# Paged sample attention merged into the tile loop of the even layer's output projection

### What does this kernel compute?

```
z = einsum('bqhd,bkhd->bhqk', q, k) / sqrt(64) + bias
log_keep = where(mask, log_sigmoid(-z), 0)
suffix = cumsum(log_keep, axis=3, reverse=True) - log_keep
a = where(mask, exp(log_sigmoid(z) + suffix), 0)
sb = einsum('bhqk,bkhd->bqhd', a, v)
y = h + (concat([pool_y, sb]) * silu(gate)) @ w_out
```

### Which lines change?

Stage S is taken out and its work is put into C. o_all goes as well: B copies each half of o to o_sb and stores it to a scratch tensor oT_even (256 KB each), and C loads a tile's part (o_in, 256 KB) with its mix.

C has 68 positions: 4 before the tile loop and four in each of the tiles 0 to 15. At each, PE does a quarter of a projection (only in a tile) and then the sample work of that position: four key pages turned, one of each sequence, through two banks C_ps_k, the page group before scored, or four value pages summed. Scores have the four strips in the inner loop. The chain (sigmoids, scan, product) goes by chunks of 512 keys, one in each position. Keys and values share one ring of eight pages. The projection keeps four banks, of which two (C_ps_t) serve for the turned mix and for the turned rows alike. x is loaded into h1 itself. ACT's queue issues the constants. The loops of C are written out.

The diff, cut to its core:

```diff
-            for pr in range(1, PAIRS):
+            for pr in range(PAIRS):
                 for c in range(CHUNKS):
-                    chunk(pr, c)
+                    half = pr * CHUNKS + c
+                    if half < 2:
+                        chunk(1, half)
+                    sp.wait_ge(s_o, half + 1)
+                    sp.dma_start(io["oT_even"][:, pr, c * CW_:(c + 1) * CW_], o_sb[:, half % 2, :]).then_inc(s_oo[half % 2], 16)
+                    if c == CHUNKS - 1 and pr + 1 < PAIRS:
+                        chunk(pr + 1, 2)
+                        chunk(pr + 1, 3)
+                        if pr + 2 < PAIRS:
+                            chunk(pr + 2, 0)
+                            chunk(pr + 2, 1)
+            for i in range(2):
+                sp.wait_ge(s_oo[i], 16 * (PAIRS * CHUNKS // 2))
...
-                    dve.tensor_copy(o_all[:, pr, (t + 1 - KB) * P:(t + 1) * P],
-                                    p_o[(pr * CHUNKS + t // KB) % 2][:, :]).then_inc(s_o, 1)
+                    half = pr * CHUNKS + t // KB
+                    if half >= 2:
+                        dve.wait_ge(s_oo[half % 2], 16 * (half // 2))
+                    dve.tensor_copy(o_sb[:, half % 2, :], p_o[half % 2][:, :]).then_inc(s_o, 1)
...
+def stage_c(nc, io, cat):
...
-                            for q in range(4):
-                                mm = pe.matmul(p_z[NS * bb:NS * bb + NS, j * P:(j + 1) * P], qz[:, bb, q, :],
-                                               kpT[:, k % 2, q, :], start=(q == 0), stop=(q == 3))
-                            mm.then_inc(s_sc, 1)
...
+        PRE = 4
+        CHUNKS = [(PAST, NK)] + [(c * W0, (c + 1) * W0) for c in range(PAST // W0 - 1, -1, -1)]
+        NCH = len(CHUNKS)
+        positions = range(-PRE, 4 * NT)
+
+        def k_group(pos):
+            return pos + PRE if pos + PRE < KG else None
+
+        def v_group(pos):
+            n = pos + PRE - KG - 1
+            return n if 0 <= n < KG else None
+
+        def scored(pos):
+            n = pos + PRE - 1
+            return n if 0 <= n < KG else None
+
+        def chain(pos):
+            for g in range(GROUPS):
+                c = pos + PRE - (g + 1) * NPG - 1
+                if 0 <= c < NCH:
+                    return g, c
+            return None
+
...
+                eng.wait_ge(s_av, n - KG * GB + 1 + (1 if n >= (KG + NPG) * GB else 0))
+
+        def load_page(eng, n):
+            grp, bb = n // GB % KG, n % GB
+            g, j = grp // NPG, grp % NPG
+            cache = "cache_k" if n < KG * GB else "cache_v"
+            if cache == "cache_v":
+                j = NPG - 1 - j
+            if n >= RING:
+                page_read(eng, n - RING)
+            at = (g * GB + bb) * NPG + j
+            phys = eng.value_load(table[0:1, at:at + 1], min_val=0, max_val=n_phys - 1)
+            eng.dma_start(pg[:, n % RING, :], io[cache][0, bass.ds(phys, 1), :, :, :].rearrange("o p h d -> p (o h d)")).then_inc(
+                s_page[n % RING], 16)
...
+        def group_after(pos):
+            n = k_group(pos)
+            if n is None and v_group(pos) is not None:
+                n = KG + v_group(pos)
+            return None if n is None else n + RING // GB
...
+            def load_mix(t):
+                sp.dma_start(mix[:, t % 2, :], io["mixgate"][t, :, :]).then_inc(s_mix_in[t % 2], 16)
+                if t < NT:
+                    sp.dma_start(o_in[:, t % 2, :, :], io["oT_even"][:, :, t * P:(t + 1) * P]).then_inc(s_o_in[t % 2], 16)
...
+            def store_xT(t):
                 sp.wait_ge(s_xr, t * 2 + 2)
...
+                sp.dma_start(io["xT"][:, :, t * P:(t + 1) * P], xT[:, :, :]).then_inc(s_xo, 16)
...
+            def store_h1(t):
+                sp.wait_ge(s_h, t * 2 + 2)
+                sp.dma_start(io["h1"][t, :, :], h1[:, t % 2, :]).then_inc(s_ho[t % 2], 16)
+
+            def next_x(t):
+                sp.wait_ge(s_ho[t % 2], 16 * (t // 2 + 1))
+                sp.wait_ge(s_xn, t + 1)
+                load_x(t + 2)
...
+            def load_w(k):
                 if k >= 2:
                     sp.wait_ge(s_wlo, k - 1)
                 sp.dma_start(w_raw[:, k % 2, :], io["w_out_even"][0, k * P:(k + 1) * P, :]).then_inc(s_w[k % 2], 16)
...
+            for pos in positions:
+                t = pos // 4
+                if pos < 0:
+                    for k in range(2 * (pos + PRE) + 2, min(KC, 2 * (pos + PRE) + 4)):
+                        load_w(k)
+                    if pos == -PRE:
+                        load_mix(1)
+                    if pos == -1:
+                        for n in range(2):
+                            sp.wait_ge(s_wlo, KC - 1 + n)
+                            load_x(n)
+                if group_after(pos) is not None:
+                    load_group(sp, group_after(pos), 0)
+                if pos >= 0 and pos % 4 == 0 and t + 2 <= NT:
+                    if t + 1 < NT:
+                        sp.wait_ge(s_mlo, 2 * t + 2)
                     sp.wait_ge(s_mt, t + 1)
-                    settle(sp, s_sp)
-                    load_mix(t + 2, slot)
-                sp.wait_ge(s_h, t * 2 + 2)
...
-            post(NT)
+                    load_mix(t + 2)
+                if pos >= 0 and pos % 4 == 3:
+                    store_h1(t)
+                    if t >= 1:
+                        store_xT(t - 1)
+                        if t + 1 <= NT:
+                            next_x(t - 1)
...
+            def turn_mix(t):
+                pe.wait_ge(s_mix_in[t % 2], 16 * (t // 2 + 1))
+                if t > 0:
+                    pe.wait_ge(s_mlo, 2 * t)
+                if t == NT:
...
+                elif t >= 3:
+                    pe.wait_ge(s_xr, 2 * (t - 2))
+                for k in range(KC):
+                    mm = pe.transpose(p_t[k // 4][:, k % 4 * P:(k % 4 + 1) * P], mix[:, t % 2, k * P:(k + 1) * P], ident[:, :])
+                mm.then_inc(s_mt, 1)
...
+            def turn_xn(t):
                 pe.wait_ge(s_xn, t + 1)
-                at_least(pe, s_xr, t * 2)
+                pe.wait_ge(s_mlo, 2 * min(t + 3, NT) if t < NT - 1 else 2 * (NT + 1))
+                if t > 0:
+                    pe.wait_ge(s_xr, 2 * t)
                 for k in range(KC):
...
+            def turn_bank(name):
+                u = use_of[name]
+                bank = p_k[u % 2]
+                if u >= 2:
+                    pe.wait_ge(s_ev[u % 2], u // 2)
+                if name[0] == "k":
+                    n = name[1] * GB + name[2]
+                    pe.wait_ge(s_page[n % RING], 16 * (n // RING + 1))
+                    for q in range(4):
+                        mm = pe.transpose(bank[:, q * P:(q + 1) * P], pg[:, n % RING, q * P:(q + 1) * P], ident[:, :])
...
+                for bb in range(GB):
+                    copied(pe, ("k", grp, bb))
+                if j % 4 == 0 and grp > 0:
+                    pe.wait_ge(s_zev, grp // 4)
+                    if j == 0:
+                        pe.wait_ge(s_zn, g)
+                for q in range(4):
+                    for bb in range(GB):
+                        mm = pe.matmul(p_z[NS * bb:NS * bb + NS, j % 4 * P:(j % 4 + 1) * P], qz[:, g, bb, q, :],
+                                       kpT[:, grp % 2, bb, q, :], start=(q == 0), stop=(q == 3), skip_group_check=True)
+                mm.then_inc(s_sc, 1)
...
+                for bb in range(GB):
+                    n = KG * GB + grp * GB + bb
+                    pe.wait_ge(s_page[n % RING], 16 * (n // RING + 1))
+                    pe.matmul(p_o[NS * bb:NS * bb + NS, :], aT[:, g, j, NS * bb:NS * bb + NS], pg[:, n % RING, :],
+                              start=(j == NPG - 1), stop=False, skip_group_check=True).then_inc(s_av, 1)
+                if j == 0:
...
+            def sample_work(pos):
+                names = uses_at(pos)
+                for name in names[0:2]:
+                    turn_bank(name)
+                if scored(pos) is not None:
+                    score(scored(pos))
+                if v_group(pos) is not None:
+                    sum_values(v_group(pos))
+                for name in names[2:]:
+                    turn_bank(name)
...
+            for t in range(NT):
+                if t < NT - 1:
+                    turn_mix(t + 1)
+                for i in range(4):
+                    project(t, i // 2, range(KC // 2 * (i % 2), KC // 2 * (i % 2 + 1)))
+                    sample_work(4 * t + i)
+                if t > 0:
+                    turn_xn(t - 1)
...
+            turn_mix(NT)
+            for n in range(2):
+                project(NT, n, range(KC))
+            turn_xn(NT - 1)
+            turn_xn(NT)
 
...
+            def x_out(t):
                 act.wait_ge(s_ht, t + 1)
...
                 for n in range(2):
...
+                    act.activation(xT[:, 4 * n:4 * n + 4, :], p_t[n][:, :].rearrange("p (k i) -> p k i", k=4),
                                    ACT.Copy).then_inc(s_xr, 1)
...
```

(85 more changed lines are left out.)

573 lines of the change are left out of this document (262 added, 311 removed).

### Where does the old version spend its time?

The page is one execution under the profiler, slowest core; times in us unless marked ns, Lnnn a source line. Parts: engine busy times, 40 slices in busy tenths (PEclk is TensorE's granted clock), DMA queues, the critical chain, the costliest instruction groups (busy, mean ns, idle before and its releaser), DMA issues. The chain is left out here.

```text
span 3578.1 us, 56273 instructions
## 1 busy us (share of the span) xinstructions
PE 3209.0 (90%) x20296; PEld 2750.2 (77%) x20296; DVE 1566.3 (44%) x2396; ACT 1249.2 (35%) x2919; POOL 898.1 (25%) x1226
## 2 busy tenths in 40 slices
PE   7999699959999896968979999999966999995799
PEld 5888488848878672727869999999946999994487
DVE  2111233448888721213226555553115677664322
ACT  3212222239999720213323111111124556551100
POOL 0000023326666512110000000000016667653000
PEclk9999799979999998988989999999977999996799
DMA  4111333362231156564443222222114444433343
GB/s 133 56 50 37 116 100 114 107 163 62 46 72 37 31 166 219 163 213 159 161 156 108 66 64 69 72 72 87 64 59 107 123 122 122 118 93 78 119 141 122
DMA packets 374315, 372.73 MB, mean 104 GB/s; under 512 B 81799, under 2 KB 292112, under 8 KB 370003
## 3 DMA queue, kind: packets, MB, share of 16 engines
q1 hardware_dynamic: 362591, 335.01, 31.7%
q0 software_dynamic: 10240, 33.56, 2.9%
q10 hardware_dynamic: 1296, 1.71, 0.2%
HBM read 257.65 MB, written 112.74 MB: 104 GB/s over the span
## 5 line engine op out<-in xcount | busy, mean ns | idle before, releaser
L1578 PE MATMUL D_ps_y<-D_xT_hi,D_w_hi 128*128 128x416 f32 x1280 | 453.0, 354 | 9.4 <-DVE D_xT_lo L1714 9.4
L1579 PE MATMUL D_ps_y<-D_xT_lo,D_w_hi 128*128 128x416 f32 x1280 | 449.1, 351 | 0.0
L1580 PE MATMUL D_ps_y<-D_xT_hi,D_w_lo 128*128 128x416 f32 x1280 | 448.8, 351 | 0.0
L816 DVE TENSOR_TENSOR_SCAN B_left<-B_ps_z,B_left,B_one 128x512 f32<-128x512 f32 (+3 forms) x272 | 289.7, 1110 | 19.4 <-ACT B_ps_z L777 17.2
L859 POOL TENSOR_TENSOR B_a<-B_take,B_left 128x512 f32<-128x512 f32 (+3 forms) x272 | 256.1, 959 | 140.8 <-PE B_ps_a L729 81.6
L1578 PEld LDWEIGHTS D_ps_y<-D_xT_hi,D_w_hi 128*128 128x128 f32 x1280 | 240.6, 188 | 12.0 <-issue 9.5
L1580 PEld LDWEIGHTS D_ps_y<-D_xT_hi,D_w_lo 128*128 128x128 f32 x1280 | 240.7, 188 | 3.1
L1579 PEld LDWEIGHTS D_ps_y<-D_xT_lo,D_w_hi 128*128 128x128 f32 x1280 | 241.3, 189 | 2.0
L775 ACT ACTIVATE B_take<-B_ps_z,B_bias 128x512 f32<-128x512 f32 (+3 forms) x320 | 209.2, 654 | 25.1 <-PE B_ps_z L719 18.2
L714 PE MATMUL B_ps_z<-B_qk 128*128 128x128 f32 (+3 forms) x928 | 192.0, 339 | 26.9 <-DVE B_bias L802 26.1
L777 ACT ACTIVATE B_ps_z<-B_ps_z,B_bias 128x512 f32<-128x512 f32 (+3 forms) x320 | 201.6, 630 | 0.0
(11 more groups left out here) (392 smaller groups left out, 6838.7 us busy)
## 6 DMA issues: line engine op xcount, KB each, us to landing
scratch_strips<-D_out SPq DMA_DIRECT2D x32, 1040.0 KB, 4.7
scratch_turned<-Q_turned SPq DMA_DIRECT2D x17, 1024.0 KB, 5.9
S_kp<-in_cache_k SPq DMA_DIRECT2D x64, 256.0 KB, 2.8
S_kp<-in_cache_k POOLq DMA_DIRECT2D x64, 256.0 KB, 2.9
S_vp<-in_cache_v SPq DMA_DIRECT2D x64, 256.0 KB, 4.5
S_vp<-in_cache_v POOLq DMA_DIRECT2D x64, 256.0 KB, 4.5
D_w_raw<-in_w_in_odd SPq DMA_DIRECT2D x32, 512.0 KB, 5.9
B_qk<-scratch_turned SPq DMA_DIRECT2D x30, 384.0 KB, 10.5
```

Source lines behind the costliest of these rows:

```text
L816: dve.tensor_tensor_scan(buf[:, hh, at:at + w][:, ::-1], p_z[n % Z][:, 0:w][:, ::-1], one[:, 0:1].to_broadcast([P, w]), buf[:, hh, at + w: ...
L1578: pe.matmul(dst, w_hi[:, slot, k, :], xT_hi[:, k, cols], start=(k == 0), stop=False)
L1579: pe.matmul(dst, w_hi[:, slot, k, :], xT_lo[:, k, cols], start=False, stop=False)
L1580: mm = pe.matmul(dst, w_lo[:, slot, k, :], xT_hi[:, k, cols], start=False, stop=(k == KC - 1))
```

### How fast was the old version?

| | |
|---|---|
| median of 3 runs | 3580.77 us (3580.74 to 3580.97) |
| the profiled execution | 3579.74 us |
| its span, first to last instruction | 3578.1 us |
| mean granted TensorE clock | 0.943 of full speed |
| PE busy | 3209.0 us, 90% of the span |
| mean of the transfers | 104 GB/s |

### What was expected?

PE (90% busy) was taken to bound C's tile loop and S's keys, transfers S's values. 3 (B) + 0.8 (gap) + 44 + 201 + 10 + 187 + 31.7 = 477.5 us replace 624.45, saving 147: 3434 us, range 3400 to 3490.

### Faster or slower?

The edit saved 4.6% of the run time.

The changed kernel took 3416.06 us (median of 4 runs, 3413.28 to 3421.6) beside 3580.87 us for the kernel before on the same chip (4 runs, 3580.74 to 3584.22): a ratio of 0.954, 95% interval 0.9523 to 0.9556, or 165 us less. The forecast was 3434 us with a range of 3400 to 3490. The profiled execution has a span of 3414.3 us.

The account below looks back on a forecast made before the run.

Parts of the forecast that it names:

- key position: C's key tiles: quarter projection 2.8 us, switch 0.2, four pages turned 2.34, scored 1.05; a key tile 28.8 us.
- extras: In C's tiles: ten turns of weights, 6 us, and two scorings of new keys, 4 us; sum 10.
- The new wait: At each tile's end the next mix's turn waits until ACT has copied both shared banks out: 1.4 us.
- The value tiles: Tiles 8 to 14 at 21.5 us each, between 19.4 by PE and 22.1 by transfers; tiles 7 to 15 together 187.
- rival 2: Transfers pace the value tiles and the start: 30 to 55 us more, 3465 to 3490 us; chance 0.14.
- The start: Ahead of tile 0: constants, then w_out slabs set the pace, last slab ready at 42.5 us; 44 us counted, bounds 38 and 50.
- Tail and B: After tile 15: project(16) starts 7.2 us late, 31.7 us together; B's end: waiting for the last store, 3 us.
- the gap: A term of 0.8 us in the sum, beside B's 3 us and the start's 44.
- Chunk 2 of B: B's load behind the last o of a pair: issued 18 us later, there about 1026.5, hidden with 4 us to spare.
- Rival 1: Scores don't overlap, strips wait for one another's weights: 80 to 93 us more, 3514 to 3527 us; chance 0.10.
- Rival 4: Value tiles at PE's 19.4, start 38, bank wait partly hidden: 36 us less, 3398; chance for below 3410: 0.12.

Follow-up runs that it names:

- turn_early: The changed kernel with the turn of xn and its copy on ACT moved ahead of the last position's page work: 3418.46 us, ratio 0.954.
- norm_later: turn_early with the norm spread over the next tile, squares behind position 0 and scaling behind position 1: 3401.65 us, ratio 0.9498.
- half_values: The changed kernel with only the first 256 of 512 columns of each value page loaded: 3402.23 us, ratio 0.9493.
- constants_first: The changed kernel with the first page loads of SP and POOL waiting until the constants have landed: 3415.45 us, ratio 0.9532.
- strips_in_turn: The changed kernel with page scores looped batch after batch, as before the change: 3451.79 us, ratio 0.9633.
- alone_in_turn: The kernel before, stages unmerged, with four pages turned in a row in stage S, then scored batch after batch: 3538.32 us, ratio 0.9871.

### Why was the prediction right, and where its sum was not?

**The mechanism was right.** S's page work fits between the projection's quarters, the score strips run beside one another, DMA works in all of C, and the clock stays at 1.00 in the loop. The stretch took 455.9 us where the sum had 477.5; the difference of 21.6 us is nearly all in one term.

**The mis-sized term is the key position.** The prediction counted 0.585 us for a page turned and 0.2 us for a switch, 6.39 us with the quarter (2.8) and the scores (1.05). Measured are 5.70: turns 1.82 for four pages instead of 2.34, quarter and switch 2.87 instead of 3.0, scores 1.01. The 0.585 us came from the old key page, whose four transposes stand between two sorts of matmul and have a handover at either side. The row that had the right price was in the same group: eight transposes of the mix in 1.03 us with the tail. Four pages now are two runs of eight, not four of four. The rest of a tile was right: 26.05 - 4 x 5.70 = 3.2 us, and the prediction's turns and bank wait are 1.8 + 1.4 = 3.2. Seven tiles at 26.05 are 182.4, and the tiles 0 to 6 with their extras 190.6. Together with tiles 7 to 15 (184.0, with the other extras) the loop has 374.6 us where the prediction had 201 + 10 + 187 = 398: 23.4 less.

**The new wait** for x_out was predicted at 1.4 us in each tile and is 1.27, 16.5 us in all. turn_early and norm_later show that it costs what it says only if ACT's norm is out of the way too: the wait and ACT's queue behind it were two limits of nearly the same height.

**The value tiles** were put at 21.5 us, between 19.4 by PE and 22.1 by transfers. Tiles 8 to 13 took 21.5 on average, which for their 6.55 MB is 305 GB/s, and half_values gives PE's own value, 19.12. The last two took 34.5 together, 3 us less than predicted. So the part of rival 2 that spoke of value tiles is true in kind, at 2 us a tile instead of the 1.1 to 2 us in each position that it needed for 3465 to 3490. The landings did not swell as it supposed: the pages of tiles 7 to 15 landed in a median of 4.5 us on SP and 4.2 on POOL, as before.

**The start** came out near its sum in part by luck. Predicted were 44 us, measured 45.7. The constants were used 16.8 us after the first issue (1256.27 - 1239.46) instead of 8, and the last slab of w_out was split 52.4 us after it (1290.62 + 1.22 - 1239.46) instead of 42.5, late by about as much. What made up for it is that tile 0 begins before that slab is ready, which the sum did not allow for: its first quarter needs only the first four slabs, and the second quarter starts at 1294.90. So 28.9 us instead of 36 lie between the constants and tile 0. The longest wait in them, 7.7 us, is for key pages (timeline of SP, PE and DVE, and the window of the wait):

```profile
1265.09 1.82 SPq L1067 DMA_DIRECT2D C_h<-in_w_out_even  x2
...
1268.77 1.73 SPq L1011 DMA_DIRECT2D C_pg<-in_cache_k  x2
...
1275.21 1.94 PE L1154 MATMUL C_ps_k<-C_ident,C_pg 128*128 128x128 f32 x8 [7.70 <-DMA C_pg<-in_cache_k]
...
1290.62 1.22 DVE L1420 TENSOR_TENSOR C_w_lo<-C_h,C_w_hi 128x1024 fp32r<-128x1024 f32 x1 [1.69 <-ACT C_w_hi L1323]
...
1266.00:1275.00 9.00, 0.76 (x5) 0.42 (x4) 3.94 (x5) 2.71 (x3) 0.80 (x2) 0.72 0.97 353
```

SP issues these pages behind a pair of slabs that has waited for the split of the first pair, and the DMA engines are full meanwhile (share 0.97). So slabs and transfers both hold the start, as the prediction's sum and its rival 2 had it, and the time at which tile 0 can begin was what the sum had wrong. constants_first agrees: it brings the constants 5.4 us sooner and tile 0 only 2.4, as PE then waits 1.34 and 1.57 us for the first pages and still 8.06 for those behind the slabs.

**Tail and B.** The tail took 32.4 us from tile 15's end to D (31.7 predicted); project(16) waits 3.6 us for m_lo, as the wait row shows, and starts 6.4 us after the end of tile 15 instead of 7.2. Its matmuls take 12.7 us instead of 11.2: after that wait the granted clock is 0.50 (1.2 GHz) from 1666 to 1669. The store at B's end and the gap took 3.06 us together instead of 3.8. Chunk 2 of B was not late: B runs some 1.9 us behind from its start on and loses nothing more at the changes of pairs. (The prediction's rows give 1025.7 for the chunk's landing, 1014.75 + 10.9, and not 1026.5; nothing hangs on it.)

**Rival 1, no overlap of the strips.** It asked for 3514 to 3527 us and is refuted for the side-by-side order by one row, 32 records in 1.08 us. The rule of the Trainium skill, "TensorE: Matmul & The Clock Gate", Part 3: Packing small matmuls, that a load overlaps running matmuls only when its row group differs, does not hold here as worded: the four strips share all their rows, and their loads overlap: by 0.11 us each the 32 would need 3.5 us one behind another, and loads and products together are done in 1.08. What is true of it in these runs is the single strip: there one load follows another. strips_in_turn and alone_in_turn put 33 and 42 us on this.

**Rival 4, better than the sum,** had 3398 from value tiles at 19.4, a start of 38 and a hidden bank wait. None of the three came by itself. The bank wait hidden in earnest (norm_later) gave 9.7 us in the key tiles and 0.9 in the others, where the transfers took it back; half_values shows that they had the next claim there.

**Where the 165 us come from,** by ratios: grouping in S alone to 0.9871; side by side to 0.9755; the merging takes the in-turn version from 0.9871 to 0.9633 and the side-by-side one from 0.9755 to 0.954. Merging, with all else that the diff holds, is worth about 0.022 to 0.024 (80 us) either way; that it is because page work which waits for transfers and for the chain of keys and values is filled with projection fits the windows (PE 92% busy in the value tiles, 66% before), but no run takes it apart. The order is worth 0.012 alone and 0.009 merged, so it and the merging nearly add. Merging without the grouping wasn't run.

**What lies outside the stretch:** the 1.9 us by which B ends later and the 2.9 us more from D on are no larger than what executions of the same code differ by. In the seven kernels of the table with the change's stage B, what lies ahead of the stretch varies from 1234.2 to 1239.7 us, and what lies behind it, the same work in all ten, from 1713.8 to 1725.5.

### What carries over to other kernels?

Take the price of an instruction from a run of the length that it will have in the new order: four transposes between two other sorts cost 0.585 us, eight in a row 0.85 to 0.97. Small products that go to separate strips are issued in rotation over the strips, not strip after strip, and that is worth having by itself before any stage is merged. When a wait sits at a tile's end, look at what the releasing engine does next before you move it: here the wait came back until ACT's norm was moved as well, and in the value tiles it went to the transfers. Read what transfers cost from a run with fewer bytes, and not from PE's wait rows alone: part of it is counted as busy time.

### What did the runs show of the hardware?

- Four matmuls with 32 weight columns each, 128 rows deep, to four strips of PSUM run side by side with their loads: 32 records in 1.08 us. Strip after strip (strips_in_turn) they take 2.46 us, with each strip's loads of 0.11 us about one behind another.
- A DMA issue on ACT's queue took 6.38 us while two other queues put on eight pages of 256 KB; with those held back it took 1.23 us (constants_first).
- In tiles 7 to 15, with transfers at 284 GB/s and a share of 0.84, PE's rows of waits for pages (5.1 us) showed little more than a third of the 13.7 us that came free with half of the values' bytes (half_values); 8.6 us were recorded as busy time.
